# Layer 0 weights by partition in long runs, and adaLN shift and scale applied per channel after the transpose

## The diff under test

The host now lays every 512-column piece of `w_ada` (both layers) and the pieces of layer 0's `w_in` out by partition, so that a partition reads one run of 16 KB (8 KB for k and v) where it read 8 runs of 1 or 2 KB. The conv weights come in two transfers of 1 MB (as written) where there were four of 512 KB. The adaLN products swap operands: 128x128 pieces of `w_ada` are the stationary side and the two conditioning vectors the moving side (2 columns), so that shift and scale come out as per-channel columns. A tile of x is only scaled by its rstd (one VectorE operation) and transposed, and VectorE then applies scale and shift in place on `HT`, 8 operations of 512 columns for a block. The first four tiles are transposed ahead of the last two `w_ada` pieces, and x tiles 4 and up wait for the conv weights.

```diff
@@ -137,11 +138,10 @@
     rope_d = din("rope", [2, 128, 96])
     conv_w4_d = din("conv_w4", [128, 128])
     mask32_d = din("mask32", [128, 32])
-    w_ada_d = [din("w_ada0", [D, 3072]), din("w_ada1", [D, 3072])]
-    ada0_rows_d = din("ada0_rows", [3, D])
+    w_ada_d = [din("w_ada0", [6, 128, KC * 512]), din("w_ada1", [6, 128, KC * 512])]
     rows_b_d = din("rows_b", [8, 2, 512])
     rows_g_d = din("rows_g", [2, 2, 512])
-    w_in_d = [din("w_in0", [D, AB_IN]), din("w_in1", [D, CD_IN])]
+    w_in_d = [din("w_in0", [128, KC * AB_IN]), din("w_in1", [D, CD_IN])]
     w_out_d = [din("w_out0", [D, D]), din("w_out1", [D, D])]
     w_four_d = din("w_four", [4, 128, 128])
     ccsc_d = din("ccsc", [128, 256])
...
     SC32 = sb("SC32", [128, 16], F32)
+    SCB = sb("SCB", [128, KC, 2], BF16)
+    SC1 = sb("SC1", [128, KC], F32)
+    A0C = sb("A0C", [128, KC, 2], F32)
+    S0C = sb("S0C", [128, KC, 2], F32)
     CCSC = sb("CCSC", [128, 256], BF16)
     ADAR = sb("ADAR", [32, 128], F32)
     ADAC = sb("ADAC", [128, 32], F32)
...
+    HBF = [AR.alloc([D], BF16) for _ in range(4)]
+    assert AR.off <= a_glu
...
+    W0f, W1f = W0[:].rearrange("p k n -> p (k n)"), W1[:].rearrange("p k n -> p (k n)")
+    WCVF = [W0f[:, 4096 * i:4096 * (i + 1)] for i in range(2)]
+    WCV = [v.rearrange("p (k n) -> p k n", k=KC) for v in WCVF]
...
@@ -293,7 +291,7 @@
 
     def sp_x0(sp, t):
         if t in (6, 7):
-            sp.wait_ge(ad_pe, 6)
+            sp.wait_ge(ad_pe, 3)
         elif t >= 4:
             sp.wait_ge(nm_hb, t - 3)
         sp.dma_start(out=xn0(t), in_=xsrc(0, t)).then_inc(d_x[xslot('norm0', t)], 16)
... 
+    def x_bank(t):
+        return 5 - t if t < 4 else 5
+
     def act_ht(act, n, t):
 
         act.wait_ge(nm_tr, n + 1)
-        bk = (4 if n == 1 else 5) if n < NT else 7
+        bk = x_bank(n)
         act.activation(HT[:, :, t * 128:(t + 1) * 128], bankb(bk).rearrange("p (k q) -> p k q", k=KC), AF.Copy).then_inc(nm_ev, 1)
 
... 
-    def dve_modulate0(dve, t):
+    def dve_norm0(dve, t):
         dve.wait_ge(nm_rs, t + 1)
-        if t == 16:
-            dve.wait_ge(ad_a, 4)
-            dve.wait_ge(ad_s, 6)
-        dve.scalar_tensor_tensor(xn0(t), xn0(t), RS[:, t:t + 1], A0[wsel(t)], op0=ALU.mult, op1=ALU.mult).then_inc(nm_t, 1)
-        dve.wait_ge(nm_t, t + 1)
-        if t >= 2:
+        if t in (4, 5):
+            dve.wait_ge(ad_pe, 2)
+        if t >= 6:
             dve.wait_ge(nm_tr, t - 1)
         if t >= 8 and t % 4 == 1:
             dve.wait_ge(px_out, 5 * (t // 4 - 1))
-        dve.tensor_tensor(HB0[t % 2], xn0(t), S0[wsel(t)], op=ALU.add).then_inc(nm_hb, 1)
+        hb = HBF[t] if t < 4 else HB0[t % 2]
+        dve.tensor_scalar(hb, xn0(t), RS[:, t:t + 1], None, op0=ALU.mult).then_inc(nm_hb, 1)
+
+    def dve_modulate0(dve, b, k0, k1):
+
+        t0, tn = BLOCKS[b]
+        w = wsel(4 * b)
+        dve.wait_ge(nm_ev, min(4 * b + 4, NT))
+        for k in range(k0, k1):
+            m = dve.tensor_scalar(HT[:, k, t0:t0 + tn], HT[:, k, t0:t0 + tn], A0C[:, k, w:w + 1], S0C[:, k, w:w + 1],
+                                  op0=ALU.mult, op1=ALU.add)
+        m.then_inc(ht_md, 1)
 
     def pe_transpose0(pe, t):
         pe.wait_ge(nm_hb, t + 1)
         if t >= 4:
             pe.wait_ge(nm_ev, t)
-        elif t >= 2:
-            pe.wait_ge(nm_ev, t - 1)
-        elif t == 1:
-            pe.wait_ge(ad_s, 4)
-        hb = HBS[t] if t < 4 else HB0[t % 2]
-        bk = 4 if t in (1, 3) else 5
+        hb = HBF[t] if t < 4 else HB0[t % 2]
+        bk = x_bank(t)
         for k in range(KC):
             m = pe.transpose(bankb(bk)[:, k * 128:(k + 1) * 128], hb[:, k * 128:(k + 1) * 128], identb[:])
         m.then_inc(nm_tr, 1)
@@ -348,23 +353,20 @@
     def sp_setup(sp):
         sp.dma_start(out=ident32[:], in_=ident_d).then_inc(d_id, 16)
         sp.dma_start(out=VL[0:NV, :], in_=vecs).then_inc(d_vl, 16)
-        sp.dma_start(out=ROWS32[0:1], in_=ada0_rows_d.rearrange("(o r) n -> o r n", o=1)).then_inc(d_rw, 16)
-        sp_x0(sp, 0)
+        for t in range(4):
+            sp_x0(sp, t)
         sp.dma_start(out=ROPE, in_=rope_d.rearrange("a p n -> p a n")).then_inc(d_rope, 16)
-        for t in range(1, 4):
-            sp_x0(sp, t)
         sp.dma_start(out=MASK32[:], in_=mask32_d).then_inc(d_cw4, 16)
         sp.dma_start(out=W4T[:], in_=conv_w4_d).then_inc(d_cw4, 16)
 
     def pool_setup(pool):
         pool.memset(NHB[:], -0.5)
         for i in (2, 0, 3, 1):
-            pool.dma_start(out=SLOT[SLOT_OF[i]], in_=w_ada_d[0].rearrange("(k q) n -> q k n", q=128)[:, :, i * 512:(i + 1) * 512]).then_inc(d_pl[SLOT_OF[i]], 16)
+            pool.dma_start(out=SLOTF[SLOT_OF[i]], in_=w_ada_d[0][i]).then_inc(d_pl[SLOT_OF[i]], 16)
         for half in range(2):
-            wload(pool, W0, [d_cg, d_w0][half], w_in_d[0], 512 + 256 * half, 256, 512 + 256 * half)
-            wload(pool, W0, [d_cg, d_w0][half], w_in_d[0], 256 * half, 256, 256 * half)
-        pool.dma_start(out=WKV, in_=w_in_d[0].rearrange("(k q) n -> q k n", q=128)[:, :, 1536:1792]).then_inc(d_kv, 16)
-        wload(pool, W1, d_w1, w_in_d[0], 1024, 512)
+            pool.dma_start(out=WCVF[half], in_=w_in_d[0][:, 4096 * half:4096 * (half + 1)]).then_inc([d_cg, d_w0][half], 16)
+        pool.dma_start(out=WKV.rearrange("p k n -> p (k n)"), in_=w_in_d[0][:, 8192:10240]).then_inc(d_kv, 16)
+        pool.dma_start(out=W1f, in_=w_in_d[0][:, 10240:14336]).then_inc(d_w1, 16)
         for c0, c1 in ((0, 15), (2063, 2078), (2334, 2352)):
             pool.memset(GLB[:, :, c0:c1], 0.0).then_inc(cv_z, 1)
         pool.memset(VA0, 1.0).then_inc(cv_z, 1)
...
@@ -379,28 +381,20 @@
         pe.wait_ge(d_id, 16)
         pe.wait_ge(d_vl, 16)
         pe.transpose(bank(0)[:, 0:NV], VL[0:NV, :], ident32[0:NV, 0:NV]).then_inc(su_pe, 1)
-        pe.wait_ge(d_rw, 16)
-        pe.wait_ge(su_dve, 1)
-        for half in range(2):
-            m = pe.matmul(bank(6 + half), ONE32[0:1, :], ROWS32[0:1, 2, half * 512:(half + 1) * 512], start=True, stop=True)
-        m.then_inc(ad_g, 1)
-        pe.wait_ge(su_dve, 5)
-        for blk, w, bk in ADA:
-            if (blk, w) == (2, 1):
-                pe.wait_ge(ad_s, 2)
-            if (blk, w) == (1, 1):
-                pe.wait_ge(ad_a, 2)
-            pe.matmul(bank(bk), ONE32[0:1, :], ROWS32[0:1, blk // 2, (blk % 2) * 512:(blk % 2 + 1) * 512], start=True, stop=False)
-            if w == 0:
-                pe.wait_ge(d_pl[SLOT_OF[blk]], 16)
-            for k in range(KC):
-                m = pe.matmul(bank(bk), SCR[:, w * 8 + k, :], SLOT[SLOT_OF[blk]][:, k, :], start=False, stop=(k == KC - 1))
+        pe.wait_ge(su_dve, 4)
+        for i, blk in enumerate(ADA_ORDER):
+            pe.wait_ge(d_pl[SLOT_OF[blk]], 16)
+            for c in range(4):
+                o = 8 * (1 - blk // 2) + 2 * c
+                for k in range(KC):
+                    m = pe.matmul(bank(6 + blk % 2)[:, o:o + 2], SLOT[SLOT_OF[blk]][:, k, c * 128:(c + 1) * 128], SCB[:, k, :],
+                                  start=(k == 0), stop=(k == KC - 1))
             m.then_inc(ad_pe, 1)
-        for t in range(4):
-            pe_transpose0(pe, t)
+            if i == 1:
+                for t in range(4):
+                    pe_transpose0(pe, t)
 
     def dve_setup(dve):
-        dve.memset(ONE32[:], 1.0).then_inc(su_dve, 1)
         dve.memset(ONESM[:], 1.0 / 512.0)
         dve.memset(EPSC[:], EPS)
         o_dve(dve.memset(BLKM[0:64, 64:128], 0.0))
...
+        dve.tensor_copy(SCB[:], SC32[:, 0:16].rearrange("p (w k) -> p k w", w=2)).then_inc(su_dve, 1)
+        o_dve(dve.tensor_scalar(SC1[:], VT[:, V_SC:V_SC + KC], 1.0, None, op0=ALU.add))
+
+        for t in range(4):
+            dve_norm0(dve, t)
...
         rope_built.append(k)
-        dve.wait_ge(ad_s, 2)
+        dve.wait_ge(o_dve.sem, k)
         dve.wait_ge(ad_pe, 1)
-        scale(0, 0, 2)
-        dve.wait_ge(ad_a, 1)
-        for t in range(4):
-            scaled(t, 0)
-        dve.wait_ge(ad_pe, 2)
-        scale(1, 0, 6)
         dve.tensor_copy(SCRW, SC32[:, 0:16].rearrange("p (w k) -> p k w", w=2).unsqueeze(2).broadcast_to([128, 8, 64, 2])).then_inc(ad_w, 1)
-        dve.wait_ge(ad_pe, 4)
-        dve.wait_ge(ad_s, 3)
-        for t in range(4):
-            shifted(t, 0)
-        dve.wait_ge(ad_pe, 5)
-        scale(0, 1, 3)
-        dve.wait_ge(ad_a, 3)
-        for t in range(4):
-            scaled(t, 1)
-        dve.wait_ge(ad_s, 5)
-        for t in range(4):
-            shifted(t, 1)
-        dve.wait_ge(nm_tr, 4)
-        dve.tensor_copy(HT[:, :, 384:512], bankb(4).rearrange("p (k q) -> p k q", k=KC)).then_inc(nm_ev, 1)
-        dve.wait_ge(ad_pe, 6)
-        scale(1, 1, 7)
+        for half in range(2):
+            ks = slice(4 * half, 4 * half + 4)
+            dve.wait_ge(ad_pe, 2 * half + 2)
+            k = o_dve(dve.tensor_tensor(A0C[:, ks, :], bank(6 + half)[:, 0:8].rearrange("p (k w) -> p k w", w=2),
```

(108 more changed lines are left out.)

## What the kernel has to compute

```python
def rms_norm(x, g):
    x32 = x.astype(jnp.float32)
    y = x32 * lax.rsqrt(jnp.mean(x32 * x32, axis=-1, keepdims=True) + EPS)
    return (y * g.astype(jnp.float32)).astype(x.dtype)

def adaln(cond, w, b):
    m = jax.nn.silu(cond) @ w + b
    return jnp.split(m, 3, axis=-1)          # shift, scale, gate

def layer_ab(x, xc, c, c_ctx, w_ada, b_ada, norm_g, w_in, ...):   # layer 0
    shift, scale, gate = adaln(c[:, None, :], w_ada, b_ada)
    cshift, cscale, cgate = adaln(c_ctx, w_ada, b_ada)
    h = rms_norm(x, norm_g) * (1 + scale) + shift       # x: 2048 x 1024 for each batch element
    hc = rms_norm(xc, norm_g) * (1 + cscale) + cshift   # 256 context rows
    u = h @ w_in                                        # w_in: 1024 x 2816
    a_val, a_gate = u[..., :512], u[..., 512:1024]      # conv branch
    q, k, v, z = ...                                    # 512, 128, 128 and 1024 columns
    y_b = blocked_attn(q, concat([ck, k]), concat([cv, v]))   # q, k: qk-RMSNorm and rotary
    y_a = conformer_conv(a_val, a_gate, conv_w, conv_b, ln_g, ln_b)
    x = x + gate * ((concat([y_a, y_b]) * silu(z)) @ w_out)
    # the context rows likewise; layer 1 mixes by FFT and neighbourhood attention; then a final RMSNorm
```

## Baseline

| | |
|---|---|
| time, median of 3 runs | 1085.75 us (1080.89 to 1087.07) |
| profiled execution: its own time | 1084.59 us |
| profiled execution: span of the slowest core | 1083.0 us (8 cores: 1064.8 to 1083.0) |
| PE busy | 949.9 us, 88% |
| ACT busy | 708.4 us, 65% |
| DVE busy | 588.8 us, 54% |
| POOL busy | 102.0 us, 9% |
| HBM read, written | 96.18 MB, 16.81 MB |

### One profiled run, no edit

The page is one execution under the profiler, slowest core; times in us unless marked ns, Lnnn a source line. Parts: engine busy times, 40 slices in busy tenths (PEclk is TensorE's granted clock), DMA queues, the critical chain, the costliest instruction groups (busy, mean ns, idle before and its releaser), DMA issues.

```text
span 1083.0 us, 20246 instructions; the slowest of 8 cores (1064.8 to 1083.0 us)
## 1 busy us (share of the span) xinstructions
PE 949.9 (88%) x6754; PEld 392.1 (36%) x6821; DVE 588.8 (54%) x1011; ACT 708.4 (65%) x950; POOL 102.0 (9%) x169
## 2 busy tenths in 40 slices
PE   4878888789899998999999997889898999999883
PEld 1333444433233332332444453334343333333331
DVE  3467787654424334433667774453423655564667
ACT  3156764579799998999867884412124868785532
POOL 6021010000000000000011011000100000001322
PEclk9899999989899998999999998999999999999997
DMA  9994662682121120601234447230630133043676
GB/s 178 163 219 66 133 98 40 88 142 60 40 49 45 39 54 1 125 8 40 79 117 125 148 137 137 98 30 1 88 30 1 11 50 55 15 99 57 133 168 227
DMA packets 59890, 91.86 MB, mean 85 GB/s; under 512 B 17639, under 2 KB 41703, under 8 KB 59661
## 3 DMA queue, kind: packets, MB, share of 16 engines
q0 software_dynamic: 41456, 38.47, 25.4%
q1 hardware_dynamic: 18334, 52.09, 15.4%
HBM read 96.18 MB, written 16.81 MB: 104 GB/s over the span
## 4 chain that ended last, share of the span: by engine, by line
PE 61%; ACT 12%; DMA 9%; DVE 8%; issue 8%; another core or an unknown queue 1%; ACTq 0%; POOL 0%; DVEq 0%; POOLq 0%; SPq 0%
PE PS L1771 8%; PE PS L874 6%; DMA YT<-w_ada 6%; ACT ARENA L947 5%; PE PS L889 5%; PE PS L1111 4%; PE PS L1128 3%; PE PS L901 3%; PE PS L1671 3%; PE PS L1748 3%; PE PS L1783 3%; PE PS L1429 3%; PE PS L1803 2%; PE PS L918 2%; PE PS L1180 2%
## 5 line engine op out<-in xcount | busy, mean ns | idle before, releaser
L947 ACT ACTIVATE ARENA<-PS 128x1024 bf16<-128x1024 f32 x292 | 274.1, 1050 | 13.3 <-PE PS L874 11.8
L874 PE MATMUL PS<-ARENA 64*128 64x512 bf16 x576 | 115.5, 393 | 11.7 <-ACT ARENA L947 7.9
L1771 PE MATMUL PS<-HT,W 128*128 128x512 bf16 (+1 forms) x398 | 92.0, 376 | 3.9 <-issue 2.5
L889 PE MATMUL PS<-ARENA 128*64 128x512 bf16 x584 | 93.8, 402 | 0.2 <-ACT ARENA L947 0.2
L1865 ACT ACTIVATE ARENA<-PS 128x1024 bf16<-128x1024 f32 (+1 forms) x68 | 65.3, 984 | 35.5 <-PE PS L1783 35.4
L874 PEld LDWEIGHTS PS<-ARENA 64*128 64x128 bf16 x576 | 31.9, 93 | 121.3 <-issue 121.3
L984 DVE TENSOR_SCALAR YT<-PS,VT 128x512 bf16<-128x512 f32 (+1 forms) x20 | 13.9, 696 | 101.4 <-PE PS L918 101.4
L1111 PE MATMUL PS<-HT,W 128*128 128x512 bf16 (+1 forms) x318 | 64.9, 358 | 0.1
L1128 PE MATMUL PS<-ARENA,YT 128*128 128x512 bf16 x278 | 63.8, 379 | 0.7 <-issue 0.2
L1671 PE MATMUL PS<-W,YT 128*128 128x512 bf16 x249 | 56.7, 379 | 8.4 <-DVE YT L1919 4.7
L901 PE MATMUL PS<-ARENA 128*32 128x256 bf16 x1168 | 59.6, 282 | 0.8 <-DVE ARENA L975 0.8
(11 more groups left out here) (237 smaller groups left out, 1645.1 us busy)
## 6 DMA issues: line engine op xcount, KB each, us to landing
YT<-w_ada POOLq DMA_DIRECT2D x12, 1024.0 KB, 13.9
XTB<-x SPq DMA_DIRECT2D x16, 512.0 KB, 5.4
xs<-ARENA SPq DMA_DIRECT2D x16, 512.0 KB, 3.1
out<-ARENA SPq DMA_DIRECT2D x12, 512.0 KB, 5.8
ARENA<-ARENA SPq DMA_DIRECT2D x64, 82.7 KB, 2.1
ARENA<-x SPq DMA_DIRECT2D x10, 512.0 KB, 4.6
ARENA<-ARENA SPq DMA_DIRECT2D x64, 65.8 KB, 2.0
W<-w_in POOLq DMA_DIRECT2D x4, 1024.0 KB, 14.9
```

What stands on the lines that cost most here:

```text
L874: m = pe.matmul(to, k, QT[64 * h:64 * (h + 1), p, b * 512:(b + 1) * 512], start=True, stop=True)
L889: pe.matmul(bank(4 + u % 2)[64 * h:64 * (h + 1), :], VA0[:, kt, 128 * h:128 * h + 64], PTs[n % NPT][:, h, :], start=first, stop=last)
L947: act.activation(PTs[n % NPT], PSt[n % 2][:, :].rearrange("p (a n) -> p a n", a=2), AF.Exp, scale=0.125).then_inc(at_e, 1)
L1771: m = pe.matmul(bank(6 + f % 2)[:, 0:tn], Wn[:, k, w0:w0 + 128], HT[:, k, t0:t0 + tn], start=(k == 0), stop=(k == KC - 1))
```

## On the chip

Change in run time: +0.45%.

| | before | after |
|---|---|---|
| time, median of 16 runs | 1085.65 us | 1090.1 us |
| ratio to before | 1 | 1.0045, 95% interval 1.0028 to 1.0061 |
| span of the eight cores in the profiled execution, mean | 1074.4 us | 1080.0 us |
| PE busy on the slowest core | 949.9 us | 926.0 us |
| DVE busy on the slowest core | 588.8 us | 568.4 us |

What follows compares the result with a forecast made beforehand. The prediction took the first 81 us as bound by weight loads on a saturated queue. Block 1 starting 14 us earlier plus 4 us in blocks 1 to 4 gave -18 us: 1068 us, 8 in 10 between 1052 and 1080.

Steps and rivals of the forecast that it cites:

- Longer runs make the loads take 15% less time, with the last `w_ada` piece near 36 us: Start of kernel: half the step from 8.4 to 11.4 GB/s per busy engine; the last piece released TensorE at 41.2 before.
- the forecast 66: Start of kernel: q weights, on the same queue as w_ada and meeting the delayed x tiles, land near 66 us, not 81.2.
- Block 0 starts at 42 to 44 us: Block 0's start, 53.8 us before, comes about 10 us earlier.
- About 6 us from the last piece to block 0, where 12.5 passed: Before block 0: 32 small products, four tiny column operations and half the in-place modulation take about 6 us.
- A cold TensorE gives back 1 us: Block 0's start: narrow adaLN products leave TensorE cold, which loses about 1 us of the gain.
- Block 1 starts 14 us earlier: Start of block 1: 14 us earlier, after block 0 starting about 10 earlier and its q products some 15 earlier.
- the q products, forecast some 15 us earlier: Block 0: its q products come some 15 us earlier, as the q weights land sooner.
- Blocks 1 to 4 gain 4 us from VectorE: VectorE swaps two 1.2 us passes a tile for one plus eight short operations: 4 us less a block, a third showing.
- The way to a slower kernel: held tiles that come late, and a modulation that delays each block by 3 us, 1092: Late x tiles 4 to 7 stall block 0 and slow modulation delays each block: about 1092 us; chance of slower 0.04.

## Afterwards

### Why the prediction was wrong

The prediction was 1068 us (1052 to 1080), faster; measured was 1090.1 us, slower by 0.45%.

**The main cause.** The host layout turned the weight packets of 1 KB into packets of 8 KB, and the transfers of the other queue, x tiles and rope table, then went one packet for each of those. Tiles of x that had landed by 20.5 us landed 8 us apart until 40.1, and the rope table (96 KB) landed at 53.5 us instead of 12.6. VectorE builds the rotary tables from it ahead of the modulation of block 0, so block 0 started at 60.6 us instead of 52.4, and block 1 at 96.6 instead of 91.9. Attention started 6.0 us later; 4.7 of them arose by the start of block 1 and 1.3 in blocks 1 to 4. Two runs show it from both sides. The old kernel with the long runs alone was 1.15% slower than before, with block 0 at 69.6 us. The changed kernel with the same long runs, but with x tiles 4 to 7 asked for straight after the first four, the small tables behind them and the rotary tables built later, was 0.31% faster than before, 0.8% faster than the change, with block 1 at 90.9 us.

The layout is not the whole of it. The changed kernel with the old short runs put back was slower still, 1.03% over before: its rope table took 15.0 us instead of 48.8 and block 0 started at 49.3 us, but block 1 only at 95.0, since tiles 4 to 7 were held until the conv weights had landed. What cost the time is the late x and rope table, and these come from the packets of the weights together with the order and the hold of the other queue.

That the queues take turns by packets is read from counts at two packet sizes. From 10 to 20 us, while both queues had work, they passed 739 and 736 packets before and 166 and 170 after, and from 5 to 41 us after the change 618 and 620; no run changed the packet size of the queue that carries x. The Trainium skill, "DMA: Bandwidth & Descriptors", section "Queues, rings and completion order", says that each DMA engine takes its queue rows in turn and switches only when a packet is through. The trace agrees, with 618 and 620 packets in the same 36 us.

Step by step:

- *Longer runs make the loads take 15% less time, with the last `w_ada` piece near 36 us.* This step failed first. The piece landed at 39.8 us where it had landed at 41.1, and from 5 to 41 us the two queues moved 185 GB/s where they had moved 184. The gain was read from what a busy engine moves: 8.4 GB/s at the start, and 11.4 in a later stretch of the kernel before, in which the weight queue ran alone and took 81% of the engines. By that measure it came true, as 7.3 KB in 725 ns are 10.1 GB/s. But it does not say what a queue gets. Before, the shares of the two queues in these 36 us add up to 112%, so packets overlapped; after, to 98%. And the engines were shared in another way: from 20 to 41 us the queue of x had been through before (0.03 MB, beside 3.23 MB of weights), and after it still took 1.23 MB, beside 2.83 MB of weights. The q weights did land at 64.4 us, near the forecast 66 (15% less time alone would give about 70), but at the cost of x: from 41 to 62 us the weight queue moved 3.19 MB instead of 2.10, and the other 0.33 instead of 2.10, as tiles 4 to 7 were held until 53.6.
- *Block 0 starts at 42 to 44 us.* It started at 60.6. The sum followed the weights alone and took x and the rope table as landed, since they had been before. With the rotary tables built only after its first products, block 0 did start at 46.8 us.
- *About 6 us from the last piece to block 0, where 12.5 passed.* Once the rope table was out of the way this came near: on the slowest core of that run the last piece landed at 39.4 us and block 0 started at 47.0, 7.6 us later. The products ended at 45.6 us, behind a transposition that waited for x tile 3, and block 0 followed 1.4 us later.
- *A cold TensorE gives back 1 us.* The direction was right and the size too small: the first 16 products of block 0 took 5.6 us where they had taken 3.8 (means of the eight cores), 1.8 us more. On the slowest core, after 15.7 us of idling, 512 columns took 0.43 us each, the 1.2 GHz level, and later 0.22, the 2.4 GHz level, while the granted clock read 1.00 in both stretches.
- *Block 1 starts 14 us earlier.* It started 4.7 us later. With only the rotary tables moved it started at 95.7, though block 0 had started 14 us earlier than in the change: tile 4 then landed 12 us after it was asked for, and TensorE waited 11.5 us. One late transfer had hidden another. And the q products, forecast some 15 us earlier, started at 84.5 us where they had started at 82.6 on the same core, though their weights had landed at 64.4.
- *Blocks 1 to 4 gain 4 us from VectorE.* They took 131.7 us where they had taken 130.4 (start of block 1 to attention). The two passes from which the gain was read, at 140 and 142 us, stood 10 us into block 2, which had started at 129.8 on that core, and not at its start. VectorE's work fell, but what left it, two passes for each tile, stood largely in the conv products' time, and what came, 2.67 us a block, stands between the rotary steps, where VectorE sets the pace. With the scale and shift left out of blocks 1 to 4, the kernel reached attention 10.0 us sooner and was 0.7% faster than the change. The freed time became waiting, as the GLU products of VectorE show between 85 and 130 us, first before (core 0), then after (core 2; busy us, mean ns, idle before, which is 0.2 to 1.8 us on the eight cores before and 5.4 to 7.0 after):

```profile
L800 DVE TENSOR_TENSOR ARENA<-PS,ARENA 128x512 bf16<-128x512 f32 x4 | 2.8, 688 | 0.2 <-PE PS L657 0.2
```

```profile
L752 DVE TENSOR_TENSOR ARENA<-PS,ARENA 128x512 bf16<-128x512 f32 x4 | 2.8, 692 | 5.5 <-PE PS L611 5.5
```

- *The way to a slower kernel: held tiles that come late, and a modulation that delays each block by 3 us, 1092.* It was given a chance of 4% and came near the measured time. Its second half was right (2.67 us a block). Its first half was hidden behind the rope table in the changed kernel, but it is real: in the changed kernel with short runs the ratio to before was 1.0103 with the hold and 1.0031 without. So the 1092 came near the measured time by luck, as what stalled the kernel was the late rope table.

The rest of the change brought nothing in sum. With short runs and nothing held, which leaves the adaLN as columns, the two conv pieces and the rope table behind the x tiles, the kernel was 0.31% slower than before. In it block 0 waited for the conv weights (5.7 to 10.1 us), so what the adaLN as columns could gain ahead of block 0 did not show. Beside 1.0115 for the layout alone, the whole change at 1.0045 shows that this rest, with the hold, suits the late tiles better, as block 0 starts 9 us sooner under the same packets; what the adaLN as columns has of that was not measured alone.

What stays open: why block 1 took 40.2 us in that kernel with short runs and nothing held, and 35.9 before. The 4.3 us are nearly the whole of its later attention (226.7 us instead of 222.3). TensorE waited there for the `w_ada` piece on all eight cores, 2.2 to 6.7 us, and before on one core only, 2.6 us, and no run shows why the piece came later.

### What to carry to other kernels

Before a transfer's layout is changed, list what else uses the DMA engines at that time: here the engines were full, larger packets on one queue added no rate, and they took their time from the other queue, whose small transfers then waited once for each packet. Put the transfers of the starved queue in the order in which they are needed, and let no in-order engine wait for a late one ahead of work that could go on. Work taken from an engine counts only where that engine sets the pace: name the chain for each stretch, and look whether the new work lands in it.

### What the hardware showed that was not expected

- The packet size of one queue set the latency of the other: a 96 KB table of 256 rows took 48.8 us to land behind packets of 8 KB and 15.0 behind packets of 1 KB, at the same total rate (185 and 183 GB/s from 5 to 41 us).
- The two queues passed equal numbers of packets, whatever their size: 739 and 736 in 10 us with weight packets of 1 KB, 166 and 170 with packets of 8 KB.
- The casting transfers gained no clear time from long runs even where the engines were not full: from 95 to 220 us a `w_ada` piece took 8.3 to 11.1 us to land before and 8.4 to 9.5 after (medians of each of the eight cores; their means are 9.2 and 8.8).
